# Queries of three of four head pairs: projected in the first phase, or during attention

**Trace summary.** The page is one execution under the profiler, slowest core; times in us unless marked ns, Lnnn a source line. Parts: engine busy times, 40 slices in busy tenths (PEclk is TensorE's granted clock), DMA queues, the critical chain, the costliest instruction groups (busy, mean ns, idle before and its releaser), DMA issues.

```text
span 1603.7 us, 56014 instructions; the slowest of 8 cores (1591.8 to 1603.7 us)
## 1 busy us (share of the span) xinstructions
PE 1468.5 (92%) x22931; PEld 738.9 (46%) x22978; DVE 884.8 (55%) x1184; ACT 1385.9 (86%) x1946; POOL 316.4 (20%) x295
## 2 busy tenths in 40 slices
PE   3889999999996899999999999999999999998993
PEld 1334444444432454455555444455544454454541
DVE  6868878877967552213554122464222356566657
ACT  3588888787774899999999999999999988898992
POOL 1224454445565110000110000011000010000000
PEclk9999999999997999999999999999999999999997
DMA  7963345335215311221122222211222031334444
GB/s 184 209 202 100 111 142 155 94 91 157 71 47 124 99 42 48 92 70 62 50 55 65 74 78 62 64 43 42 78 87 78 29 88 32 130 126 155 138 155 158
DMA packets 43961, 155.95 MB, mean 97 GB/s; under 512 B 5568, under 2 KB 7232, under 8 KB 41408
## 3 DMA queue, kind: packets, MB, share of 16 engines
q1 hardware_dynamic: 41696, 144.90, 28.7%
q0 software_dynamic: 2016, 7.47, 3.1%
HBM read 106.86 MB, written 52.95 MB: 100 GB/s over the span
## 4 chain that ended last, share of the span: by engine, by line
PE 74%; DVE 9%; issue 7%; ACT 6%; DMA 2%; POOL 1%; DVEq 0%; SPq 0%; POOLq 0%; ACTq 0%
PE psx L1128 26%; PE psx L974 13%; PE psx L1154 12%; PE psx L1170 6%; PE psx L1107 5%; ACT pt L1302 5%; PE psx L1024 2%; PE psx L1035 2%; DVE rc L1563 1%; PE psx L987 1%; PE psx L1045 1%; PE psx L1004 1%; PE psx L1091 1%; PE psx L1085 1%; DVE ob L1525 1%
## 5 line engine op out<-in xcount | busy, mean ns | idle before, releaser
L1302 ACT ACTIVATE pt<-psx 128x512 bf16<-128x512 f32 (+2 forms) x1306 | 1001.7, 898 | 54.2 <-PE psx L1128 50.3
L1128 PE MATMUL psx<-qr,kt 128*32 128x512 bf16 (+3 forms) x9216 | 744.4, 365 | 17.8 <-ACT pt L1302 9.9
L1128 PEld LDWEIGHTS psx<-qr,kt 128*32 128x32 bf16 x9216 | 300.7, 95 | 345.4 <-issue 239.2
L1154 PE MATMUL psx<-pt,vp 128*32 128x512 bf16 (+3 forms) x4608 | 340.0, 362 | 5.1 <-issue 3.5
L1509 DVE TENSOR_TENSOR rr<-psx,xo 128x512 f32<-128x512 f32 x128 | 88.0, 690 | 371.8 <-PE psx L1107 370.7
L1170 PE MATMUL psx<-pt,vp 128*32 128x512 bf16 (+3 forms) x2304 | 226.8, 363 | 2.1 <-issue 2.1
L1668 POOL TENSOR_TENSOR ps<-px,eb 128x512 bf16<-128x512 f32 x128 | 169.6, 1344 | 178.2 <-ACT px L1271 153.2
L1693 POOL COPY swp<-rc 64x512 f32<-64x512 f32 x31 | 19.5, 628 | 910.2 <-DVE rc L1548 910.2
L1107 PE MATMUL psx<-wo,g 128*32 128x512 bf16 x1792 | 156.2, 383 | 14.3 <-DVE g L1536 6.7
L1154 PEld LDWEIGHTS psx<-pt,vp 128*32 128x32 bf16 x4608 | 137.3, 96 | 65.0 <-issue 9.5
L974 PE MATMUL psx<-ho,w3g 128*128 128x512 bf16 x499 | 119.4, 383 | 5.6 <-DVE qst L1435 3.9
(11 more groups left out here) (140 smaller groups left out, 1599.1 us busy)
## 6 DMA issues: line engine op xcount, KB each, us to landing
xt<-xt SPq DMA_DIRECT2D x15, 2048.0 KB, 10.6
xo<-x_own SPq DMA_DIRECT2D x32, 512.0 KB, 4.3
r_spill<-rr SPq DMA_DIRECT2D x32, 512.0 KB, 3.1
xo<-r_spill SPq DMA_DIRECT2D x32, 512.0 KB, 4.3
out<-ob SPq DMA_DIRECT2D x32, 512.0 KB, 2.9
q_spill<-qst SPq DMA_DIRECT2D x32, 256.0 KB, 4.2
g_spill<-sg SPq DMA_DIRECT2D x16, 512.0 KB, 3.9
qr<-q_spill SPq DMA_DIRECT2D x32, 256.0 KB, 3.5
```

Of the source, the lines that this page charges most:

```text
L1128: m = e.matmul(PSX[rows, o:o + 512 - c0], lhsT=KT[hh][:, k0:k0 + 32], rhs=QR[m_ % 4][:, hh, c0:512], start=True, stop=not (diag and t == 0))
L1154: m = e.matmul(bank(VB)[32 * c:32 * c + 32, c0:512], lhsT=VP[:, kbs[t], 2 * hh, 32 * half:32 * half + 32], rhs=PT[(2 * d + hh) % 5][:, t, ...
L1302: m = e.activation(out=PT[k % 5][:, part, 0:w], in_=src, func=AF.Exp)
```

**Starting point.**

| what | us |
|---|---|
| median of 3 runs | 1607.37 |
| lowest and highest run | 1599.32, 1607.78 |
| span of the profiled execution, slowest core | 1603.7 |
| span of the other seven cores | 1591.8 to 1599.2 |
| TensorE busy | 1468.5 (92%) |
| ScalarE busy | 1385.9 (86%) |
| VectorE busy | 884.8 (55%) |

**Reference program.**

```python
h = rmsnorm(x, norm_gain)
proj = h @ w_in          # q_lat (256), kv_lat (128), k_rope (32), window q/k/v, gate (1024)
...
q = (rmsnorm(q_lat, q_a_norm) @ w_q_b).reshape(B, S, 8, 64 + 32)
q_nope, q_pe = q[..., :64], rope(q[..., 64:], positions)
kv = (rmsnorm(kv_lat, kv_a_norm) @ w_kv_b).reshape(B, S, 8, 64 + 64)
k_nope, v = kv[..., :64], kv[..., 64:]
s = (q_nope @ k_nope + q_pe @ k_pe) * 96 ** -0.5      # causal, softmax over all keys
o_a = softmax(s) @ v
...                                                   # o_b: sliding window of 128
y = concat(o_a, o_b) * silu(gate)
out = rmsnorm(x + y @ w_out, final_norm)
```

**Modification.** In the first phase only the heads of pair 1 (h = 0, 1) are projected and rotated. The normalised latents QN are stored to DRAM, one 256 KB transfer a slab. During attention, for each of the 24 chunks of pairs 2 to 4, a latent block and its rotation table are loaded, two new fillers (`q`) project one head each from it, and VectorE multiplies each with the table straight into QR. QR has three buffers in place of four. QN is double-buffered, and STEP goes from 57 to 54.

```diff
-    STEP = 57.0
+    STEP = 54.0
...
-            for h in range(8):
-                base += [("qh", j, h)] + ([("vs", o)] if h == 1 else []) + ([("qs", j, h // 2)] if h in (3, 5, 7) else [])
+            base += [("qh", j, 0), ("vs", o), ("qh", j, 1)] + [("qs", j, u) for u in (1, 2, 3)]
...
-    q_dram = nc.dram_tensor("q_spill", [NSL, 128, 8, 512], BF16, kind="Internal").ap()
+    q_dram = nc.dram_tensor("q_spill", [NSL, 128, 2, 512], BF16, kind="Internal").ap()
+    qn_dram = nc.dram_tensor("qn_spill", [NSL, 128, 2, 512], BF16, kind="Internal").ap()
...
+        q_first = 0
+        for m in range(NSL, 4 * NSL):
+            begin = [sidx[chunks[m - n] + (0, 0)] for n in (2, 0)]
+            q_first = max(begin[0] + 2, q_first + 14)
+            for h in range(2):
+                assert q_first < begin[1] - 9
+                keys.append((("q", m, h), q_first, begin[1] - 9 + h))
...
-        for part, (lo, hi, more) in enumerate(((0, cut, 5 * n_os + len(keys) - 16), (cut, NS - 20, 3 * (len(split) - n_os) + 16))):
+        for part, (lo, hi, more) in enumerate(((0, cut, 5 * n_os + len(keys) - 16 + 8 * NSL), (cut, NS - 20, 3 * (len(split) - n_os) + 16 + 24))):
...
+                    if en[0] == "q":
+                        debt -= UNIT
+                        q_at[en[1]] = k
...
+                elif k == "qn":
+                    j = en[1]
+                    for i in range(2):
+                        q.wait_ge(free_sem("ql", j, i), freed("ql", j, i))
+                    e.dma_start(out=qn_dram[j], in_=QN[j % 2][:]).then_inc(s_qnd[j % 2], 16)
...
+                elif en[0] == "q":
+                    n, h = en[1], 2 * (chunks[en[1]][0] - 1) + en[2]
+                    q.wait_ge(s_wq2, 16)
+                    q.wait_ge(s_qnl[n % 2], 16 * ((n - NSL) // 2 + 1))
+                    for i in range(2):
+                        for c in range(4):
+                            w0 = 128 * h + 32 * c
+                            m = e.matmul(b[32 * c:32 * c + 32, :], lhsT=WQ2[:, i, w0:w0 + 32], rhs=QL[n % 2][:, i, :], start=(i == 0), stop=(i == 1))
...
-                q.wait_ge(s_ql[m_ % 4], 16 * (m_ // 4 + 1))
+                if m_ < NSL:
+                    q.wait_ge(s_ql[m_ % 3], 16 * (m_ // 3 + 1))
+                else:
+                    for h in range(2):
+                        wait_read(q, ("q", m_, h))
...
+                elif en[0] == "q":
+                    m = en[1]
+                    pm, jm = chunks[m - 3]
+                    q.wait_ge(s_qk, sidx[(pm, jm, 1, last_slot(jm))] + 1)
+                    q.wait_ge(s_tab1, 1)
+                    q.wait_ge(s_tabl, 32 * (m - NSL + 1))
+                    q.wait_ge(s_ff[bk], n + 1)
+                    e.tensor_tensor(out=QR[m % 3][:, en[2], :], in0=b, in1=TABL[:], op=ALU.mult).then_inc(s_fr[bk], 1)
```

More of the change, by code:

```diff
@@ L60 @@
     ("G", "sc"): 1.45, ("G", "yq"): 1.4, ("G", "vp1"): 4.0, ("G", "ebm"): 5.4,
[1 row of a table removed]
[1 row of a table added]
 }
-WAY = {"x": 10.5, "q": 6.0, "late": 6.0, "tabx": 4.0, "tabo": 5.0, "kr": 4.0, "g": 7.0, "posi": 8.0, "qr": 10.0}
+WAY = {"x": 10.5, "q": 6.0, "late": 6.0, "tabx": 4.0, "tabo": 5.0, "kr": 4.0, "g": 7.0, "posi": 8.0, "qr": 10.0, "qn": 6.0}
 GROUPS = ("b", "ss", "kv", "kr", "ks", "vs", "kvss", "ql", "qss", "qs", "qh", "gate", "sc", "pv", "eb")
@@ L200, in schedule @@
                 if b[2] == 1:
-                    add("V", ("qn", j), at(f) + 5, [("A", ("qss", j)), ("P", ("qh", j - 1, 7)) if j else None])
+                    add("V", ("qn", j), at(f) + 5, [("A", ("qss", j)), ("P", ("qh", j - 2, 1)) if j >= 2 else None, ("S", ("qn", j - 2)) if j >= 2 else None])
+                    add("S", ("qn", j), at(f) + 7, [("V", ("qn", j))])
                     latents.append(("P", ("qss", j)))
@@ L208, in schedule @@
                 h = b[2]
-                m = 4 * j + h // 2
                 add("P", b, at(f), [("V", ("qn", j)), D("wq"), ("P", ("qh", j, h - 1)) if h else None])
-                add("V", b, at(f) + 1, [("P", b), ("S", ("q", m - 3)) if m >= 3 else None, ("S", ("tabo", j)) if j else D("tab0")])
+                add("V", b, at(f) + 1, [("P", b), ("S", ("q", j - 3)) if j >= 3 else None, ("S", ("tabo", j)) if j else D("tab0")])
                 frees[b] = ("V", b)
@@ L214, in schedule @@
                     dead = [("P", en) for en in (("ks", o), ("kr", j), ("vs", o), ("ss", o), ("ql", j, 1))] if final and h == 1 else []
-                    add("S", ("q", m), at(f) + 2, [("V", b)] + dead)
+                    add("S", ("q", j), at(f) + 2, [("V", b)] + dead)
                 if h == 0 and j:
-                    add("S", ("tabo", j), at(f) - 10, [late if j >= 2 else None, ("V", ("qh", j - 1, 7))])
+                    add("S", ("tabo", j), at(f) - 10, [late if j >= 2 else None, ("V", ("qh", j - 1, 1))])
         gates = [gate_no(c) for c in (range(8 * j, 8 * j + 8))]
@@ L262, in schedule @@
             for k in range(4):
-                add("P", ("b", k), at(0.97) + k, [D("wkv"), ("V", ("vs", o)), ("P", ("qh", j, 7)), ("P", ("b", k - 1)) if k else None])
+                add("P", ("b", k), at(0.97) + k, [D("wkv"), ("V", ("vs", o)), ("P", ("qh", j, 1)), ("P", ("b", k - 1)) if k else None])
                 add("V", ("b", k), at(0.98) + k, [("P", ("b", k))])
@@ L415, in build @@
         W2 = ca.get("w2", [128, 8, 256], BF16)
-        WQ = ca.get("wq", [128, 2, 1024], BF16)
+        WQ = ca.get("wq", [128, 2, 256], BF16)
         QST = [ca.get("qst%d" % i, [128, 2, 512], BF16) for i in range(3)]
+        QN = [ca.get("qn1", [128, 2, 512], BF16)]
         RS2 = ca.get("rs2", [128, 512], F32)
+        ca.p += 1024
         B0 = ca.p
@@ L445, in build @@
         SQ2 = ca.get("sq2", [128, 2, 512], BF16)
-        QN = ca.get("qn", [128, 2, 512], BF16)
+        QN = [ca.get("qn0", [128, 2, 512], BF16)] + QN
         kvn_off = A0 - 2 * S
@@ L469, in build @@
         pa = Arena(A0, B0)
-        QR = [pa.get("qr%d" % i, [128, 2, 512], BF16) for i in range(4)]
+        QR = [pa.get("qr%d" % i, [128, 2, 512], BF16) for i in range(3)]
+        QL = [pa.get("ql0", [128, 2, 512], BF16)]
         VP = pa.get("vp", [128, S // 128, 3, 64], BF16)
@@ L479, in build @@
         pb = Arena(B0, SBUF_END)
-        YT = pb.get("yt", [128, 4, TO], BF16)
+        YT = pb.get("yt", [128, 3, TO], BF16)
+        WQ2 = pb.get("wq2", [128, 2, 768], BF16)
+        TABL = pb.get("tabl", [128, 512], F32)
+        QL += [pb.get("ql1", [128, 2, 512], BF16)]
         WO = pb.get("wo", [128, 8, 1024], BF16)
@@ L528, in build @@
         s_qd = [sem("q%d_stored" % i) for i in range(3)]
+        s_qnd = [sem("q_latent%d_stored" % i) for i in range(2)]
+        s_wq2 = sem("wq_rest_loaded")
+        s_tab1 = sem("later_table_ones_set")
+        s_tabl = sem("later_table_loaded")
+        s_qnl = [sem("q_latent%d_loaded" % i) for i in range(2)]
         s_gact = sem("gate_act_step")
@@ L538, in build @@
         s_vp1 = sem("vp_ones_made")
-        s_ql = [sem("q%d_loaded" % i) for i in range(4)]
+        s_ql = [sem("q%d_loaded" % i) for i in range(3)]
         s_gl = [sem("g%d_loaded" % i) for i in range(4)]
@@ L598, in build @@
         cidx = {ch: m for m, ch in enumerate(chunks)}
+        home = (2, 0, 1, 2)
         slots = [(p, j, hh, s) for p, j in chunks for s in range(4 * j + 3) for hh in range(2)]
@@ L633, in build @@
         fill = {k: [] for k in range(-1, NS + 1)}
-        gy_at, ga_at, on_at, ob_at = {}, {}, {}, {}
+        gy_at, ga_at, on_at, ob_at, q_at = {}, {}, {}, {}, {}
         last_piece = {}
@@ L753, in wait_q_stored, with wait_qn_stored @@
                 q.wait_ge(s_qd[i % 3], 16 * (i // 3 + 1))
+        def wait_qn_stored(q, n):
+            for i in range(max(0, n - 2), n):
+                q.wait_ge(s_qnd[i % 2], 16 * (i // 2 + 1))
         def wait_built(q, p, kb):
@@ L807, in load_tabo @@
                 if j >= 1:
-                    q.wait_ge(free_sem("qh", j - 1, 7), freed("qh", j - 1, 7))
+                    q.wait_ge(free_sem("qh", j - 1, 1), freed("qh", j - 1, 1))
                 e.dma_start(out=TABO[64:96, :], in_=tab_dram[b, 0, r:r + 32, :]).then_inc(s_tabo, 16)
@@ L837, in sync_prog @@
                     q.wait_ge(s_h, 8 * NT)
-                    wait_q_stored(q, 4 * min(4, NSL - 2))
-                    for m in range(min(4, NSL - 2)):
-                        e.dma_start(out=QR[m][:], in_=q_dram[m, :, 0:2, :]).then_inc(s_ql[m], 16)
+                    wait_q_stored(q, min(3, NSL - 2))
+                    for m in range(min(3, NSL - 2)):
+                        e.dma_start(out=QR[m][:], in_=q_dram[m]).then_inc(s_ql[m], 16)
+                elif k == "qn":
[3 more added lines that the diff above has]
+                    e.dma_start(out=qn_dram[j], in_=QN[j % 2][:]).then_inc(s_qnd[j % 2], 16)
                 elif k == "kr":
@@ L847, in sync_prog @@
                 elif k == "q":
-                    j, hp = en[1] // 4, en[1] % 4
-                    for h in (2 * hp, 2 * hp + 1):
```

(78 more changed lines are left out.)

1 line of the change is left out of this document (added), and 2 rows, old and new, of the table WORK.

**After the run.** Slower: a run takes 0.74% more time than it did.

| | before | after |
|---|---|---|
| median on record, us | 1605.69 (7 runs) | 1613.63 (7 runs) |
| ratio after / before | | 1.0074, 95% interval 1.004 to 1.0109 |
| span of the profiled execution | 1603.7 | 1609.6 |

What follows compares the result with a forecast made beforehand. TensorE was taken to bound both phases, with ScalarE close behind in attention. From 1607.4 us, 27 us came off the first phase and 22 us went onto attention, giving about 1602 us, range 1588 to 1615.

Steps and rivals of the forecast that it cites:

- The loads replace loads of equal size: Attention's loads: the new loads take the place of loads of equal size, so they add nothing to the sum.
- Removed from the first phase: First phase: 96 matmuls (21 us), 4 us of idle time and perhaps 2 us at the change of phase go, about 27 us.
- the extra at the change of phase: Change of phase, where VectorE is the limit: six rotations go, worth perhaps 2 us beyond the matmuls.
- Added to attention: Attention: 48 fillers, 96 sets of four matmuls at 0.23 us, add 22 us, nearly all of it lengthening the phase.
- The rival that was named: Attention's single filler bank: turns cost 0.75 us, not 0.46; 36 us, about 1616 us; slower by over 0.5% had chance 0.19.

**Why the prediction missed: latents that came too late.**

The change moves the query projections of three of the four head pairs out of the first phase into fillers of attention. The prediction was 1602 us with a range of 1588 to 1615, and forecast no clear change, leaning to faster. Measured: 1613.6 us, a ratio of 1.0074 (1.004 to 1.0109), so slower. Its range holds the time, but its direction is wrong. By the ratio the outcome is one to which it gave a chance of 0.19, slower by over 0.5%.

**The main cause.** TensorE waits for the latents that attention now has to load. With one rotation-table buffer, a chunk's table, and the latents issued behind it, are loaded only when the chunk before has been rotated, and at three places the next chunk's projection stands two slots (about 2 us) later. On the slowest core TensorE stood still 13.0 us in three waits, and after the longest ran for 4 us at about half its clock; the three chunks of attention in which this happens grew from 87.2 to 106.3 us, by 19.1 of the 28.1 us that attention lost. With a second table buffer and the loads a chunk earlier, all arithmetic kept, these waits were gone, the three chunks took 89.1 us, attention shrank by 15.7 us (1085.4 to 1069.7), and the kernel took 1598.6 us, a ratio of 0.9941 (0.9922 to 0.996) to the kernel before. So the loss turns into a gain by that alone.

**"The loads replace loads of equal size."** This is the step that failed: the new loads stood in the sum at nothing, and their waits cost 16 to 17 us of attention (15.7 of the whole phase, 17.2 of the three chunks, came back with the loads made early). Size was never the question. Before, finished queries were loaded straight into one of four buffers, some three chunks ahead of their use. After, a load, a projection and a rotation stand in a row behind one shared table buffer. The prediction asked how much is moved and not when the load can start and who stands behind it. The in-order lists of SyncE and TensorE turn up to 6 us of lateness into idle time for TensorE and ScalarE both. The Trainium skill ("DMA: Bandwidth & Descriptors", Rules for kernel authors) tells to issue a transfer early and to wait for it late. Here it was issued late, and the kernel with the second table buffer, where it is issued early, agrees with that (1598.6 us against 1613.6).

**Removed from the first phase: 27 us forecast, 22.6 measured.** The mechanism was right, the size 4 us too high. The matmuls came off at their price: at the first tile of the last slab the median core is 22.3 us ahead (404.1 to 381.8 us), 84 matmuls at 0.216 being 18.1 us; the rest would be fewer waits, which no run took apart. What did not come is the extra at the change of phase, where VectorE was full before (9.48 of 10 us). It is no longer full there (7.73 of 10), yet TensorE is busy for 5.93 of 10 us: its waits there are for the last window attention, for GpSimd's products (GpSimd 8.83 of 10 busy) and for VectorE. One limit was taken away and the next stood beside it.

**Added to attention: 22 us of TensorE work at full price.** Too high by more than half, and it hid the miss above. With half of the added matmuls left out, 11 us by their own price, attention fell by 5.2 us with the stalls in place and by 3.8 us without them (4.6 and 4.9 us in the mean span of the cores). If price goes with number, all 96 sets cost 8 to 10 us; that is an estimate from those runs. It fits the rest: with the stalls gone, attention is 12.4 us longer than before, not 22. The prediction read TensorE's 1000.0 busy of 1040 us as 40 us of room and no more. But a matmul is recorded as 0.38 us long while sets follow each other at 0.216, so TensorE can wait up to about 0.16 us for ScalarE behind each group and still read as busy. Where a query filler comes every two slots, two slots take 1.94 us with it whole, TensorE's own pace, and 1.83 to 1.90 us with half of it, where TensorE's sets alone would take 1.73. ScalarE's exponentials, 0.904 us apart at the least and split in two in every fifth slot, need 1.83 us for two slots. So part of the added work fell into waits that the busy share does not show. The paces come from a stretch of one core; no run changed ScalarE's.

**The rival that was named.** The strongest way to the other side was a filler turn of 0.75 us in place of 0.46, waiting for reads or loads, 36 us in all and 1616 us. The time is near it and "loads" was in it, but that nearness is luck: it was told of as a price that every one of the 48 turns pays. The trace of the slowest core shows three turns that wait up to 6.0 us for the load, and 45 that do not.

**The end, not forecast.** After the last exponential the kernel takes 36.5 us, not 33.0. The list of attention's fillers is now longer, so that a pair of output blocks comes due at slot 1084 of 1088 and not at 1080. On the slowest core of after VectorE normalises them (2.48 us) right ahead of reading the last accumulators, which hold up the end:

```profile
1576.39 2.48 DVE L1592 SCALAR_TENSOR_TENSOR ob<-rr,ss,fg 128x1024 f32<-128x1024 f32 x2
1578.78 0.68 DVE L1612 COPY ya<-psx 128x512 f32<-128x512 f32 x1
```

On the slowest core before, four other instructions lie between that normalisation and this reading:

```profile
1567.89 2.47 DVE L1525 SCALAR_TENSOR_TENSOR ob<-rr,ss,fg 128x1024 f32<-128x1024 f32 x2
...
1572.90 0.68 DVE L1545 COPY ya<-psx 128x512 f32<-128x512 f32 x1
```

This cause is read from the traces; no run took it away, and with a second table buffer, with half of each projection, and with both, the end was as long (36.1 to 36.3 us).

**The sum again.** -22.6 in the first phase, about +19 in the chunks with the late loads (17 of it goes with the loads made early), +9 in the rest of attention, +3.5 at the end: +9 us as a mean of the cores in the profiled executions, beside 8 us between the medians and 12 by the ratio. Still open is how the 9 to 12 us of attention outside the stalls split between added matmuls (8 to 10 by the estimate) and the new order of the other fillers: with the loads early and half of the added matmuls left out, attention is still 8.6 us longer than before (1065.9 against 1057.3), which by the same estimate leaves some 5 us that those matmuls do not explain.

**What to carry to other kernels.**

When work moves from a place where its input lay ready to one where it is loaded, price the load by its lead and not by its size: find the buffer that frees last, the transfers ahead of it in the issuing list, and the shortest distance between two users in the schedule, since a mean spacing of 34 slots says nothing of the two that stand 2 apart. A second small buffer (2 KB a partition here), with the loads issued a chunk earlier, was worth 15 us. And with two engines each over 94% busy in one phase, compare their paces, start to start in one slot, and not their busy shares: added work costs only what it puts the engine behind the other. Half of the work left out is a cheap run that gives the price.

**What the runs showed of the hardware.**

A wait of TensorE in the middle of a busy phase costs more than itself. Behind the 6.00 us stall the granted clock was 0.51 over 4 us, and matmuls of 512 columns that take 376 to 390 ns when undisturbed took up to 634 ns. With a second table buffer the stretch from 1067 to 1078 us ran at clock 1.00, and at 0.73 without. The three chunks with the waits got 17 us shorter with it (106.3 to 89.1, median of the cores), where the waits had been 11.9 us as a mean of the cores.

Short waits of TensorE do not show as idle time. With half of each query projection left out, recorded TensorE idle time between the first and last exponential hardly moved (43.8 to 45.2 us, mean of the cores, loads early in both) while attention got 3.8 us shorter; the score groups next to those fillers grew from 0.62 to 0.67 us and more.

A load of 256 KB took 2.5 to 4.7 us from issue to landing, median 2.8, in the changed kernel. At the longest stall, though, the latents were issued 3.2 us after VectorE had read the last result that they were held up by (1068.33 to 1071.54): the queueing ahead of the transfer cost as much as the transfer.
